# Mean squares of x from a token-major copy, one chunk ahead, in the projection stage of a decoder layer

## The chip, the cores and the metric

One Trainium2 chip; the program runs on its 8 cores at once, and no core talks to another. The metric is the device time of the slowest core, in microseconds (us). Cores 0 to 3 are one die, cores 4 to 7 the other. PE is the matrix engine, DVE the vector engine, ACT the scalar engine, POOL the GpSimd engine, SP the engine that only issues transfers here.

## The reference, cut to what matters

```
def rmsnorm(x, g):
    y = x * rsqrt(mean(x * x, axis=-1) + EPS)
    return y * g

h = rmsnorm(x, g_mix)          # x is (2048 tokens, 1024)
z = h @ w_in                   # gates, conv input, q, k, v, forget logits
...                            # conv mixer, forgetting attention, w_o, ConvFFN, final rmsnorm
```

Everything is float32. The layer that follows z (gated convolution, causal attention with a forget bias, output projection, gated MLP, final norm) is not touched by the change.

## The kernel before, in words

**Who computes what.** Each core owns 256 tokens of the output, and computes the keys and values of all tokens that those may see: x is placed so that the sequence ends with the core's own tokens, and zeros stand ahead of it. So all 8 cores run the same instructions on 2048 tokens.

**The stage.** `project` takes x channel-major (channels on partitions, tokens along the free dimension) in 4 chunks of 512 tokens. Each chunk is a tile `x_raw` of 8 channel blocks of 128 x 512. ACT writes x times the gain, rounded (`x_hi`), DVE the remainder (`x_lo`); weights are split the same way, by ACT (`high`) and POOL (`low`). Every product is three matmuls for each of 8 channel blocks: high x high, high x low, low x high. The products follow the list `OUTS`: in chunks 0 to 2, 4 key products (128 x 512, called k0 to k3 below) and then 8 value products (128 x 260, v4 to v11); in chunk 3 the values come first; behind them 4 query and 5 convolution products. They go to a ring of 6 PSUM banks: product n waits until bank n - 6 has been emptied (`bank_free`). Keys are emptied by DVE (times `rstd_row`), ACT (`k_hi`), POOL (`k_lo`), and two stores to DRAM issued by SP; values by ACT and DVE (times `rstd_col`) and one store for each 128 tokens. There are two buffers of either kind, so the third key waits for the first key's store.

**The norm.** The reciprocal root of the mean square, rstd, is not needed for the products, only for emptying them. Before the change, for chunk j: ACT squares `x_raw` in place (L573, two halves), DVE sums the 8 channel blocks (`x_sum`, L665) into `ssum`, PE multiplies by a matrix of ones (`sum_squares`, L484), so that each partition of a PSUM bank (`row_ps`) holds the row of sums, ACT takes the root (L579), DVE the reciprocal (L670): `rstd_row`. For the values, DVE masks the row by the identity (L677) and sums it (L680) into `rstd_col`, one number for each token, tokens on partitions. SP may load the next chunk of x only when `x_sum` has read the squares.

**The order of work.** All is written out by hand: each engine's instructions are one list, and wait on semaphores in that order. PE issues `sum_squares(j)` behind k3 in chunk 0 and behind the second product in chunks 1 to 3. The first two key products are interleaved (`first_products`).

**The start.** SP issues the loads of two key slabs and of x's first chunk, in pieces, then key slab 2, four small vectors, and the slabs 3 to 7 (3 is a key slab, 4 to 7 are the value weights) with a wait each: `w_raw` has 3 places, so slab s waits until POOL has split slab s - 3. ACT rounds slabs 2 and 3, squares x (L573), rounds slabs 4 to 7 (L194) and then takes the root.

Of the kernel before, what the change touches and what calls it, by code (L numbers as in the profile page):

```python
# [263 lines left out]
def project(nc, k, a, d, psum, slabs, conv):  # L264

    with ExitStack() as ctx:
# [13 lines left out]
        ssum = m.sb("ssum", [P, BANK])  # L280
        rms_row = m.sb("rms_row", [P, BANK])
# [27 lines left out]
        x_squared = m.sem("x_squared")  # L309
        ssum_ready = m.sem("ssum_ready")  # L310
        row_summed = m.sem("row_summed")
        rms_ready = m.sem("rms_ready")
        masked = m.sem("rstd_masked")
        rstd_ready = m.sem("rstd_ready")
# [54 lines left out]
        def _(sp):  # L369
            def load_x(j, piece):  # L370
                sp.dma_start(x_raw[:, 2 * piece:2 * piece + 2, :], a["x_chunks"][j, piece]) \
                    .then_inc(x_loaded[piece], DMA)
# [105 lines left out]
        def _(pe):  # L478
            def sum_squares(j):

                pe.wait_ge(ssum_ready, j + 1)
                if j >= 1:
                    pe.wait_ge(rms_ready, j)
                nc.tensor.matmul(row_ps, k["ones"][:, :], ssum[:, :], start=True, stop=True).then_inc(row_summed, 1)  # L484
# [52 lines left out]
            for n, key in enumerate(OUTS):  # L537
# [3 lines left out]
                if j < CHUNKS and i == (KT - 1 if j == 0 else 1):  # L541
                    sum_squares(j)
                if key == ("k", CHUNKS - 1, 1):
                    pe.wait_ge(consts_built, 1)
                    pe.wait_ge(gate_dve, 2)
                    pe.wait_ge(rms_ready, CHUNKS)
# [12 lines left out]
        def _(act):  # L559
# [10 lines left out]
            def x_square(j, half):  # L570
                cs = slice(4 * half, 4 * half + 4)
                act.wait_ge(x_split, C * j + 4 * half + 4)
                nc.scalar.activation(x_raw[:, cs, :], x_raw[:, cs, :], ACT.Square).then_inc(x_squared, 1)  # L573

            def root_mean_square(j):
                act.wait_ge(row_summed, j + 1)
                if j >= 1:
                    act.wait_ge(rstd_ready, 2 * j)
                nc.scalar.activation(rms_row[:, :], row_ps, ACT.Sqrt, bias=k["eps"][:, :],  # L579
                                     scale=1.0 / D).then_inc(rms_ready, 1)  # L580

# [7 lines left out]
            def value_high(key):  # L589
# [3 lines left out]
                act.wait_ge(rstd_ready, 2 * j + 2)  # L593
# [59 lines left out]
        def _(dve):  # L653
# [7 lines left out]
            def x_sum(j):  # L661
                dve.wait_ge(x_squared, 2 * (j + 1))
                if j >= 1:
                    dve.wait_ge(row_summed, j)
                v.tensor_reduce(ssum[:, :], x_raw[:, :, :].rearrange("p c t -> p t c"), AX.X,  # L665
                                ALU.add).then_inc(ssum_ready, 1)

            def reciprocals(j):
                dve.wait_ge(rms_ready, j + 1)
                v.reciprocal(rstd_row[:, j % 2, :], rms_row[:, :]).then_inc(rstd_ready, 1)  # L670
                dve.wait_ge(rstd_ready, 2 * j + 1)

            def columns(j):

                dve.wait_ge(consts_built, 1)
                diagonals = ssum[:, :].rearrange("p (t n) -> p t n", n=P)
                v.tensor_tensor(diagonals, rstd_row[:, j % 2, :].rearrange("p (t n) -> p t n", n=P),  # L677
                                k["ident"][:, :].unsqueeze(1).broadcast_to([P, TB, P]), ALU.mult).then_inc(masked, 1)
                dve.wait_ge(masked, j + 1)
                v.tensor_reduce(rstd_col[:, TB * j:TB * (j + 1)], diagonals, AX.X, ALU.add).then_inc(rstd_ready, 1)  # L680
                dve.wait_ge(rstd_ready, 2 * j + 2)

            def scale_key(key):
# [4 lines left out]
                if key[0] == "k":  # L688
                    v.tensor_tensor(k_f[:, n % 2, :], ring_bank(no), rstd_row[:, key[1] % 2, :],
# [57 lines left out]
            x_sum(0)  # L747
            dve.wait_ge(vectors_loaded, 4 * DMA)
            for n, key in enumerate(OUTS):
                j, i = n // PER_CHUNK, n % PER_CHUNK  # L750
                if i == 0 and j < CHUNKS:
                    reciprocals(j)
                    if j == last:
                        columns(j)
                    if j == last:
                        v.tensor_copy(conv.rstd[:, :], rstd_row[:, j % 2, own_cols]).then_inc(rstd_copied, 1)
                if j < last and i == KT - 1:
                    columns(j)
# [9 lines left out]
                if j + 1 < CHUNKS:  # L768
# [3 lines left out]
                    elif i == C + 2 + later // 2:  # L772
                        x_sum(j + 1)
# [1038 lines left out]
```

## Time and profile before

| | |
|---|---|
| median of 3 runs | 638.6 us (635.61, 638.6, 646.69) |
| span of the profiled execution, slowest core (4) | 640.3 us |
| spans of the 8 cores in it | 625.1 to 640.3 us |
| busy, core 4 | PE 91%, PE weight loads 86%, DVE 66%, ACT 48%, POOL 44% |
| DMA traffic, core 4 | 104.23 MB, mean 163 GB/s |
| projection stage | from 0 to about 239 us on core 4 |

The profiled execution lists its span, first to last instruction of the slowest core, and no other time. The span is 1.7 us over the median of the runs without a profile. All rows below are of this one execution, of core 4 where no other core is named. In them a matmul's start is exact and its end modelled; two matmuls in a row show the pace by their starts.

### The profile page before, as it was taken

The page shows a single profiled execution, that of the slowest core. Times are in us where ns is not written, and L with a number is a line of the kernel's source. Part 1 is how long each engine was busy: PE and PEld are TensorE (multiplying, and loading weights), DVE is VectorE, ACT ScalarE, POOL GpSimd, SP SyncE. Part 2 cuts the span into 40 slices and gives each one's busy share as a digit, 9 for nine tenths or more (in the row PEclk, how much of TensorE's full clock was granted, in tenths as well). Part 3 has the DMA queues.
Part 4 walks back from the last instruction along what each step waited for, and adds up shares of the span by engine and source line. Part 5 has one row for each costly group of instructions (what it writes and reads, how often), then busy time and mean ns, then how long its engine had stood idle before and what let it go on. Part 6 is the DMA issues. An engine that isn't in the chain of part 4 may idle for free. (4 is left out here: it accounts for less than half of the span.)

```text
span 640.3 us, 10969 instructions; the slowest of 8 cores (625.1 to 640.3 us)
## 1 busy us (share of the span) xinstructions
PE 584.6 (91%) x4244; PEld 550.1 (86%) x4244; DVE 424.2 (66%) x589; ACT 306.3 (48%) x500; POOL 280.5 (44%) x170
## 2 busy tenths in 40 slices
PE   7998799999899975899979998969999999999974
PEld 5798589899898975888978997959999999999974
DVE  2553655654824343687788976686887888877874
ACT  4634226026133333138957686545445454455543
POOL 3831020020007577417645563653566555665522
PEclk8998999999999987889989999989999999999997
DMA  7688276476347988997878970562455454565412
GB/s 221 179 186 143 94 194 134 131 137 136 93 172 109 169 206 207 216 248 173 193 173 188 238 189 13 203 214 79 163 192 183 179 189 151 189 191 172 164 34 67
DMA packets 48908, 104.23 MB, mean 163 GB/s; under 512 B 5404, under 2 KB 25532, under 8 KB 47164
## 3 DMA queue, kind: packets, MB, share of 16 engines
q1 hardware_dynamic: 48712, 103.52, 62.8%
q8 instruction: 34, 0.56, 0.4%
q14 instruction: 18, 0.15, 0.1%
q10 hardware_dynamic: 144, 0.00, 0.0%
HBM read 84.32 MB, written 19.19 MB: 162 GB/s over the span
## 5 line engine op out<-in xcount | busy, mean ns | idle before, releaser
L201 POOL TENSOR_TENSOR w_lo<-w_raw,w_hi 128x1024 fp32r<-128x1024 f32 (+1 forms) x72 | 179.9, 2513 | 158.1 <-ACT w_hi L194 158.1
L84 PE MATMUL psum<-h_hi,w_hi 128*128 128x258 f32 x352 | 103.2, 293 | 6.4 <-DVE h_lo L1661 5.8
L85 PE MATMUL psum<-h_lo,w_hi 128*128 128x258 f32 x352 | 100.1, 285 | 0.0
L86 PE MATMUL psum<-h_hi,w_lo 128*128 128x258 f32 x352 | 99.8, 284 | 0.0
L194 ACT ACTIVATE w_hi<-w_raw 128x1024 fp32r<-128x1024 f32 (+1 forms) x72 | 73.5, 1050 | 31.2 <-DMA w_raw<-in_w_own 12.7
L84 PEld LDWEIGHTS psum<-h_hi,w_hi 128*128 128x128 f32 x352 | 66.9, 190 | 11.1 <-DVE h_lo L1661 6.9
L84 PE MATMUL psum<-w_hi,x_hi 128*128 128x260 f32 x256 | 74.0, 289 | 2.4 <-DVE logits L704 2.4
L1021 POOL TENSOR_TENSOR p_lo<-p_sb,p_hi 128x516 fp32r<-128x516 f32 x37 | 49.2, 1337 | 54.8 <-ACT p_hi L1162 54.4
L86 PE MATMUL psum<-w_hi,x_lo 128*128 128x260 f32 x256 | 73.0, 285 | 0.0
L85 PE MATMUL psum<-w_lo,x_hi 128*128 128x260 f32 x256 | 72.8, 284 | 0.0
L472 POOL TENSOR_TENSOR k_lo<-k_f,k_hi 128x512 fp32r<-128x512 f32 (+1 forms) x20 | 23.7, 1186 | 104.7 <-ACT k_hi L587 104.7
L85 PEld LDWEIGHTS psum<-h_lo,w_hi 128*128 128x128 f32 x352 | 67.4, 191 | 0.1
L86 PEld LDWEIGHTS psum<-h_hi,w_lo 128*128 128x128 f32 x352 | 67.3, 191 | 0.0
L84 PE MATMUL psum<-x_hi,wk_hi 128*128 128x512 f32 x128 | 52.7, 412 | 3.1 <-DVE x_lo L658 3.0
L1156 ACT ACTIVATE p_sb<-psum 128x516 f32<-128x516 f32 x64 | 38.2, 597 | 33.3 <-PE psum L1074 29.6
L1532 PE MATMUL psum<-ff_hi,dn_hi 128*128 128x256 f32 x176 | 49.5, 281 | 4.5 <-DVE dn_lo L1699 4.5
L84 PEld LDWEIGHTS psum<-w_hi,x_hi 128*128 128x128 f32 x256 | 49.0, 191 | 3.2 <-DVE logits L704 2.9
L86 PE MATMUL psum<-x_hi,wk_lo 128*128 128x512 f32 x128 | 50.9, 398 | 0.0
L85 PE MATMUL psum<-x_lo,wk_hi 128*128 128x512 f32 x128 | 50.8, 397 | 0.0
L1242 DVE TENSOR_TENSOR run_max<-run_max,psum 128x516 f32<-128x516 f32 x56 | 38.6, 689 | 18.5 <-PE psum L1054 12.6
L85 PEld LDWEIGHTS psum<-w_lo,x_hi 128*128 128x128 f32 x256 | 48.9, 191 | 0.6 <-issue 0.5
L1534 PE MATMUL psum<-ff_lo,dn_hi 128*128 128x256 f32 x176 | 49.3, 280 | 0.0
(193 smaller groups left out, 1617.0 us busy)
## 6 DMA issues: line engine op xcount, KB each, us to landing
w_raw<-in_w_up SPq DMA_DIRECT2D x44, 512.0 KB, 4.4
dn_raw<-in_w_down SPq DMA_DIRECT2D x22, 512.0 KB, 3.7
v_d<-v_st SPq DMA_DIRECT2D x16, 512.0 KB, 4.6
w_raw<-in_w_own SPq DMA_DIRECT2D x16, 512.0 KB, 7.6
v_h<-v_d SPq DMA_DIRECT2D x8, 1024.0 KB, 8.4
x_raw<-in_x_chunks SPq DMA_DIRECT2D x15, 512.0 KB, 7.8
k_hi_d<-k_hi SPq DMA_DIRECT2D x16, 256.0 KB, 4.6
k_lo_d<-k_lo SPq DMA_DIRECT2D x16, 256.0 KB, 6.4
```

The source lines that it names most:

```text
L84: nc.tensor.matmul(out, l_hi, r_hi, start=start and n == 0, stop=False)
L85: nc.tensor.matmul(out, l_hi, r_lo, start=False, stop=False)
L86: last = nc.tensor.matmul(out, l_lo, r_hi, start=False, stop=stop and n == len(parts) - 1)
L194: self.nc.scalar.activation(hi, raw, ACT.Copy).then_inc(self.hi_ready, 1)
L201: self.nc.gpsimd.tensor_tensor(lo, raw, hi.bitcast(F32), ALU.subtract).then_inc(self.split, 1)
L472: g.tensor_tensor(k_lo[:, n % 2, cols], k_f[:, n % 2, cols], k_hi[:, n % 2, cols].bitcast(F32), ALU.subtract).then_inc(k_split, 1)
L1021: g.tensor_tensor(p_lo[:, n % SPLIT_RING, :, :], p_sb[:, n % P_RING, :, :], p_hi[:, n % SPLIT_RING, :, :].bitcast(F32), ALU.subtract).then ...
L1156: nc.scalar.activation(p_sb[:, n % P_RING, :, :], score_ps(n), ACT.Exp).then_inc(exp_done, 1)
L1242: v.tensor_tensor(run_max[:, :, :], run_max[:, :, :], first_ps, ALU.max).then_inc(maxed, 1)
L1532: nc.tensor.matmul(to, dn_hi[:, f % 2, cols], ff_hi[:, f % 2, :], start=f == 0 and c % 2 == 0, stop=False, skip_group_check=True)
L1534: nc.tensor.matmul(to, dn_hi[:, f % 2, cols], ff_lo[:, f % 2, :], start=False, stop=False, skip_group_check=True)
```

## The change

Three things change, all in `project`. (1) A second copy of x, token-major (128 tokens on partitions, 1024 channels), is loaded: 16 tiles of 128 x 1024 into two buffers `x_tok`, and ACT squares each with its accumulating output, which gives one sum for each token (`mean_sq`). (2) ACT takes the root of 4 columns, DVE the reciprocal of 128 x 4 (`rstd_col`), and lays it on a diagonal (`diagonals`, 128 x 512); PE multiplies the ones by it (`spread`), and ACT copies the bank to `rstd_row` (`take_row`). (3) The order: in chunk j the tiles of chunk j + 1 are squared behind products 1, 3, 6 and 8, DVE makes the diagonal behind product 9, PE spreads it behind product 10; for chunk 0 PE spreads behind k2. `x_raw` is no longer squared, so SP loads its next chunk when it has been split. The tiles of chunk 0 are loaded in front of slabs 3 and 5.

```
@@ block.sync
+            def load_tok(n):
+                if n >= 2:
+                    sp.wait_ge(tok_squared, n - 1)
+                sp.dma_start(x_tok[:, n % 2, :], a["x_tokens"][n]).then_inc(tok_loaded[n % 2], DMA)
             def load_x(j, piece):
+                if j >= 1:
+                    sp.wait_ge(x_split, C * (j - 1) + 2 * piece + 2)
...
             for s in range(RAW, KV_SLABS):
+                if s in (RAW, RAW + 2):
+                    for n in range(2):
+                        load_tok(s - RAW + n)
                 slabs.load(sp, s)
...
                 if j + 1 < CHUNKS:
-                    sp.wait_ge(ssum_ready, j + 1)
                     for piece in range(4):
                         load_x(j + 1, piece)
+                    for n in range(2):
+                        load_tok(TB * (j + 1) + n)
...
                         store_key(key)
+                        elif key[2] >= 2:
+                            load_tok(TB * (j + 1) + key[2])
@@ block.tensor
-            def sum_squares(j):
-                pe.wait_ge(ssum_ready, j + 1)
-                if j >= 1:
-                    pe.wait_ge(rms_ready, j)
-                nc.tensor.matmul(row_ps, k["ones"][:, :], ssum[:, :], start=True, stop=True).then_inc(row_summed, 1)
+            def spread(j):
+                pe.wait_ge(diag_ready, j + 1)
+                if j >= 1:
+                    pe.wait_ge(row_ready, j)
+                nc.tensor.matmul(row_ps, k["ones"][:, :], diagonals[:, :], start=True, stop=True).then_inc(row_spread, 1)
...
-                if j < CHUNKS and i == (KT - 1 if j == 0 else 1):
-                    sum_squares(j)
+                if key == ("k", 0, KT - 2):
+                    spread(0)
+                if j + 1 < CHUNKS and i == SPREAD_AFTER:          # PER_CHUNK - 2 = 10
+                    spread(j + 1)
@@ block.scalar
-            def x_square(j, half): ...
+            def tok_square(n):
+                act.wait_ge(tok_loaded[n % 2], DMA * (n // 2 + 1))
+                nc.scalar.activation(x_tok[:, n % 2, :], x_tok[:, n % 2, :], ACT.Square,
+                                     accum_out=mean_sq[:, n:n + 1]).then_inc(tok_squared, 1)
             def root_mean_square(j):
+                act.wait_ge(tok_squared, TB * (j + 1))
+                cols = slice(TB * j, TB * (j + 1))
+                nc.scalar.activation(rms_col[:, cols], mean_sq[:, cols], ACT.Sqrt, bias=k["eps"][:, :],
                                      scale=1.0 / D).then_inc(rms_ready, 1)
+            def take_row(j):
+                act.wait_ge(row_spread, j + 1)
+                if j >= 2:
+                    act.wait_ge(bank_free, PER_CHUNK * (j - 1))
+                nc.scalar.activation(rstd_row[:, j % 2, :], row_ps, ACT.Copy).then_inc(row_ready, 1)
...
             act.wait_ge(consts_set, 1)
-            x_square(0, 0)
-            x_square(0, 1)
             for s in range(K_SLABS, KV_SLABS):
-                slabs.high(act, s)
+                tok_square(s - K_SLABS)
+                if s % 2 == 1:
+                    slabs.high(act, s - 1)
+                    slabs.high(act, s)
+            root_mean_square(0)
...
                 if i == 0 and j < CHUNKS:
-                    root_mean_square(j)
+                    take_row(j)
...
-                    elif i < C + 2:
-                        x_square(j + 1, i - C)
+                    if i in TOK_AFTER:                            # (1, 3, 6, 8)
+                        tok_square(TB * (j + 1) + TOK_AFTER.index(i))
+                    if i == TOK_AFTER[-1]:
+                        root_mean_square(j + 1)
@@ block.vector
-            def x_sum(j): ...
-            def reciprocals(j): ...       (128 x 512)
-            def columns(j): ...
+            def reciprocals(j):
+                cols = slice(TB * j, TB * (j + 1))
+                dve.wait_ge(consts_built, 1)
+                dve.wait_ge(rms_ready, j + 1)
+                v.reciprocal(rstd_col[:, cols], rms_col[:, cols]).then_inc(col_ready, 1)
+                dve.wait_ge(col_ready, j + 1)
+                if j >= 1:
+                    dve.wait_ge(row_spread, j)
+                v.tensor_tensor(diagonals[:, :].rearrange("p (t n) -> p t n", n=P),
+                                k["ident"][:, :].unsqueeze(1).broadcast_to([P, TB, P]),
+                                rstd_col[:, cols].unsqueeze(2).broadcast_to([P, TB, P]), ALU.mult).then_inc(diag_ready, 1)
...
                 if key[0] == "k":
+                    dve.wait_ge(row_ready, key[1] + 1)
...
-            x_sum(0)
             dve.wait_ge(vectors_loaded, 4 * DMA)
+            reciprocals(0)
...
-                    elif i == C + 2 + later // 2:
-                        x_sum(j + 1)
+                    if i == TOK_AFTER[-1] + 1:
+                        reciprocals(j + 1)
```

## Rows read from the trace of the kernel before

**Rows 1.** The cores' spans and granted clocks; the slowest and one of the two fastest.
```profile
core 4: 640.3 us, clock 0.963
...
core 7: 625.1 us, clock 0.970
```

**Rows 2.** What PE waited for, 0 to 240 us: total, times, longest.
```profile
PE psum L484 <- DVE ssum L665: 6.6, 2, 4.2
...
PE psum L84 <- DVE logits L704: 2.4, 1, 2.4
```

**Rows 3.** Timeline of PE in order of time: start, duration, line; k3, values, the later chunks.
```profile
27.75 0.39 PE L84 MATMUL psum<-x_hi,wk_hi 128*128 128x512 f32 x1
...
33.20 1.02 PE L484 MATMUL psum<-ssum,ones 128*128 128x512 f32 x2
33.65 0.69 PE L84 MATMUL psum<-w_hi,x_hi 128*128 128x260 f32 x1
...
61.27 0.40 PE L84 MATMUL psum<-x_hi,wk_hi 128*128 128x512 f32 x1
...
77.66 1.27 PE L84 MATMUL psum<-x_hi,wk_hi 128*128 128x512 f32 x1
...
81.50 0.39 PE L86 MATMUL psum<-x_hi,wk_lo 128*128 128x512 f32 x1
...
90.60 0.28 PE L84 MATMUL psum<-w_hi,x_hi 128*128 128x260 f32 x1
...
113.56 0.40 PE L84 MATMUL psum<-x_hi,wk_hi 128*128 128x512 f32 x1
...
136.22 0.28 PE L84 MATMUL psum<-w_hi,x_hi 128*128 128x260 f32 x1
...
167.51 1.12 PE L484 MATMUL psum<-ssum,ones 128*128 128x512 f32 x2 [2.43 <-DVE ssum L665]
...
185.70 0.40 PE L84 MATMUL psum<-x_hi,wk_hi 128*128 128x512 f32 x1
```

**Rows 4.** Timeline of ACT, 18 to 40 us: start, duration, idle before and its releaser.
```profile
19.30 1.06 ACT L194 ACTIVATE wk_hi<-w_raw 128x1024 fp32r<-128x1024 f32 x1 [0.66 <-DMA w_raw<-in_w_k]
20.27 3.70 ACT L573 ACTIVATE x_raw<-x_raw 128x2048 f32<-128x2048 f32 x2
...
32.30 1.08 ACT L194 ACTIVATE w_hi<-w_raw 128x1040 fp32r<-128x1040 f32 x1 [1.85 <-DMA w_raw<-in_w_v]
33.39 1.28 ACT L579 ACT_TABLE_LOAD   x1
34.69 0.69 ACT L579 ACTIVATE rms_row<-psum,eps 128x512 f32<-128x512 f32 x1
```

**Rows 5.** Transfers of the value slabs issued before 60 us: count, size, median us to landing.
```profile
w_raw<-in_w_v SPq DMA_DIRECT2D x4, 520.0 KB, 5.5
```

**Rows 6.** Busy time by engine, granted clock, DMA share, GB/s, 8 to 16 us.
```profile
8.00:16.00 8.00, 6.82 (x23) 5.06 (x24) 4.14 (x6) 4.87 (x8) 3.41 (x3) 0.79 0.91 266
```

**Rows 7.** Timeline of POOL: the split of slab 4.
```profile
25.01 2.45 POOL L201 TENSOR_TENSOR w_lo<-w_raw,w_hi 128x1040 fp32r<-128x1040 f32 x1 [1.39 <-ACT w_hi L194]
```

**Rows 8.** Groups of instructions by line and form, 0 to 190 us: count, busy us, mean ns.
```profile
L665 DVE TENSOR_REDUCE ssum<-x_raw 128x512 f32<-128x4096 f32 x4 | 29.8, 7448 | 5.3 <-ACT x_raw L573 5.3
...
L658 DVE SCALAR_TENSOR_TENSOR x_lo<-x_raw,g_mix,x_hi 128x512 fp32r<-128x512 f32 x32 | 28.4, 897 | 27.7 <-ACT x_hi L567 27.7
...
L700 DVE SCALAR_TENSOR_TENSOR v_st<-psum,rstd_col,v_st 128x256 fp32r<-128x256 f32 x32 | 15.3, 479 | 37.3 <-ACT v_st L597 37.3
...
L597 ACT ACTIVATE v_st<-psum,rstd_col 128x256 fp32r<-128x256 f32 x32 | 14.3, 469 | 32.4 <-DMA v_d<-v_st 20.9 <-PE psum L86 6.5 <-DVE rstd_col L680 4.9
L670 DVE RECIPROCAL rstd_row<-rms_row 128x512 f32<-128x512 f32 x4 | 13.4, 3353 | 13.2 <-ACT rms_row L579 13.2
...
L704 DVE SCALAR_TENSOR_TENSOR logits<-psum,rstd_col,b_f 128x4 f32<-128x4 f32 x32 | 6.9, 215 | 0.0
...
L677 DVE TENSOR_TENSOR ssum<-rstd_row,ident 128x512 f32<-128x512 f32 x4 | 2.7, 682 | 0.0
```

**Rows 9.** The value stores, 0 to 200 us: landing times, all 16.
```profile
DMA to landing us min/median/max: 2.6/4.6/7.5
```

More of the change, by code:

```diff
@@ L264, in project @@
 def project(nc, k, a, d, psum, slabs, conv):
+    TOK_AFTER = (1, 3, 6, 8)
+    SPREAD_AFTER = PER_CHUNK - 2
     with ExitStack() as ctx:
@@ L279, in project @@
         pad_bias = m.sb("pad_bias", [P, T])
-        ssum = m.sb("ssum", [P, BANK])
-        rms_row = m.sb("rms_row", [P, BANK])
+        x_tok = m.sb("x_tok", [P, 2, D])
+        mean_sq = m.sb("mean_sq", [P, T])
+        rms_col = m.sb("rms_col", [P, T])
+        diagonals = m.sb("rstd_diagonals", [P, BANK])
         rstd_row = m.sb("rstd_row", [P, 2, BANK])
@@ L308, in project @@
         x_split = m.sem("x_split")
-        x_squared = m.sem("x_squared")
-        ssum_ready = m.sem("ssum_ready")
-        row_summed = m.sem("row_summed")
+        tok_loaded = m.sems("tok_loaded", 2)
+        tok_squared = m.sem("tok_squared")
         rms_ready = m.sem("rms_ready")
-        masked = m.sem("rstd_masked")
-        rstd_ready = m.sem("rstd_ready")
+        col_ready = m.sem("rstd_col_ready")
+        diag_ready = m.sem("rstd_diag_ready")
+        row_spread = m.sem("row_spread")
+        row_ready = m.sem("rstd_row_ready")
         bank_free = m.sem("bank_free")
@@ L545, in _ @@
                     pe.wait_ge(gate_dve, 2)
-                    pe.wait_ge(rms_ready, CHUNKS)
+                    pe.wait_ge(row_ready, CHUNKS)
                     flat = gate[0][:, :, :].rearrange("p h t -> p (h t)")
@@ L592, in value_high @@
                 act.wait_ge(projected, NO[key] + 1)
-                act.wait_ge(rstd_ready, 2 * j + 2)
+                act.wait_ge(col_ready, j + 1)
                 if n >= 2:
@@ L659, in x_low @@
                                        x_hi[:, j % 2, c, :].bitcast(F32), ALU.mult, ALU.subtract).then_inc(x_split, 1)
-            def x_sum(j):
-                dve.wait_ge(x_squared, 2 * (j + 1))
-                if j >= 1:
[L664 to L681, printed above, removed]
+            def reciprocals(j):
[4 more added lines that the diff above has]
+                dve.wait_ge(col_ready, j + 1)
+                if j >= 1:
+                    dve.wait_ge(row_spread, j)
+                v.tensor_tensor(diagonals[:, :].rearrange("p (t n) -> p t n", n=P),
+                                k["ident"][:, :].unsqueeze(1).broadcast_to([P, TB, P]),
+                                rstd_col[:, cols].unsqueeze(2).broadcast_to([P, TB, P]), ALU.mult).then_inc(diag_ready, 1)
             def scale_key(key):
@@ L746, in _ @@
                 x_low(0, c)
-            x_sum(0)
             dve.wait_ge(vectors_loaded, 4 * DMA)
+            reciprocals(0)
             for n, key in enumerate(OUTS):
                 j, i = n // PER_CHUNK, n % PER_CHUNK
-                if i == 0 and j < CHUNKS:
-                    reciprocals(j)
+                if i == 0:
                     if j == last:
-                        columns(j)
-                    if j == last:
+                        dve.wait_ge(row_ready, CHUNKS)
                         v.tensor_copy(conv.rstd[:, :], rstd_row[:, j % 2, own_cols]).then_inc(rstd_copied, 1)
-                if j < last and i == KT - 1:
-                    columns(j)
                 if key[0] == "v":
@@ L1797 @@
         in_maps.append(shared | {
+            "x_tokens": placed.reshape(T, P, D),
             "x_chunks": np.ascontiguousarray(parts.transpose(0, 2, 4, 3, 1)),
@@ L1802 @@
         })
-    nc = bacc.Bacc("TRN2", target_bir_lowering=False, num_devices=1)
+    nc = bacc.Bacc("TRN2", target_bir_lowering=False, num_devices=1, dynamic_dma_scratch_size=1024)
     args = {n: nc.dram_tensor(f"in_{n}", v.shape, F32, kind="ExternalInput").ap() for n, v in in_maps[0].items()}
```

7 lines of the change are left out of this document (removed).

## The prediction

> **What bounds the kernel now.** I read the list of cores first: the slowest, core 4, spans 640.3 us, core 7 only 625.1 [rows 1]. The instructions are identical, so 15 us between cores are waits, not work. The busy table says PE 91%, so what the change can win is PE's idle time in this stage and the slow matmuls behind it. The view of waits says what PE lacked there: 6.6 us for `ssum`, 2.4 us for an emptied bank (`logits`) [rows 2]. Then I took PE's timeline and measured stretches that do the same work [rows 3]:
> - Keys of a chunk and their sum: chunk 2 takes 136.22 - 113.56 = 22.66 us without a wait, chunk 1 takes 90.60 - 61.27 = 29.33. Loss 6.67: `x_sum` (7.4 us on DVE [rows 8]) comes behind the last values, PE stands before its sum, and restarts slowly.
> - Values of a chunk: chunk 1 takes 113.56 - 90.60 = 22.96, chunk 0 takes 61.27 - 33.65 = 27.62. Loss 4.66: keys are emptied late, because rstd is late, so the ring runs full.
> - Chunk 3: PE waits 2.43 for `ssum` in the middle of its values.
> Together **13.8 us**. All three go through a late rstd or the long reduction. After the stage nothing is touched.
>
> **The change, part by part.**
>
> *Removed on DVE.* For each chunk the reduction (7448 ns) and the reciprocal of 128x512 (3353), with one masked sum; added is a reciprocal of 128x4, for which the nearest row is the 128x4 operation at 215, and a diagonal of 128x512 at 682 [rows 8]. DVE has slack from here on; nothing of it lies on the path but the 0.22 and 0.68 where PE waits for the diagonal.
>
> *Removed on ACT.* Two squares of 128x2048, 3.70 us a chunk [rows 4]; added are four of 128x1024 with the sum, a tiny root and a copy of a bank (0.69 by the old root [rows 4]). The accumulating square has no row: from below it costs a quarter of 3.70, 0.93; from above I allow 1.3, as a sum written out by itself could cost no less than a tiny operation more (0.22) over the 1.06 of the 128x1024 copy. I take 1.06, the row of the same size. In chunks 1 to 3 this lies beside PE's 44 us a chunk and costs nothing; that cover is gone in chunk 0.
>
> *Later chunks.* Behind the change rstd of chunk j + 1 is there before its keys, SP's next x isn't held by `ssum_ready`, and SP reaches it when the last value of chunk j - 1 is stored. So I take the whole 13.8 back. The four 128x512 sums of 0.45 (33.65 - 33.20 [rows 3]) are kept, only elsewhere. Moved past the queues: SP issues two tiles behind the x pieces, and one each behind the stores of k2 and k3, with waits for squares that ACT does three products earlier or more; who is queued behind them are the value stores, priced under the slower rival.
>
> *Chunk 0, the price.* `spread(0)` stands on PE behind k2, so k3 can't start before the diagonal is there. Before, k3 starts at 27.75 [rows 3] and needs no rstd. The diagonal needs ACT's root, and that stands behind the rounding of slab 7. Before, that rounding ends at 33.39 [rows 4]. Now the way to it is longer, step by step:
> - Slab 3 is rounded at 19.30, when it lands [rows 4]. Two tiles, 1.05 MB, are now queued ahead of it, in a stretch that moves 266 GB/s at a share of 0.91 [rows 6]: between 0 and 3.9 us. The queue is nearly full, so I take 3.9: 23.2.
> - Round it (1.06), square tiles 0 and 1 (2.1), round slab 4 (1.06): 27.4.
> - SP issues tiles 2 and 3 only behind the first two squares, at 25.3 and 26.4, and slab 5 behind them, at 26.9. A slab takes 5.5 to land [rows 5]; of the two tiles ahead between none and both (3.9) count. One, 2.0: slab 5 is there at 34.4.
> - Round slab 5 (1.08), square tiles 2 and 3 (2.1), round slabs 6 and 7 (2.1): 39.7. Slab 7 isn't later: slab 4 is split by 27.4 + 2.45 [rows 7], and 5.5 later it is there, 35.4.
> - Table load 1.28, as before [rows 4], a 128x4 root 0.2, reciprocal 0.22, diagonal 0.68, the spread's own matmul 0.45: k3 starts at **42.6**.
> With every low bound (no delay by tiles, squares of 0.93) the same sum gives 36.1, with every high one 45.4.
> So k3 is later by 42.6 - 27.75 = 14.85, less 0.45, as that matmul stood behind k3 before. And PE comes back slowly: behind the idle time at 77 us the eight steps from 77.66 to 81.50 took 3.84 us against 1.82 at the full pace of 5.45 us for 24 (27.75 to 33.20) [rows 3], so 2.0 more. In that restart starts of 0.43 us apart, against 0.23, are the level of 1.2 GHz instead of 2.4. Price: **16.4 us** (9.9 to 19.2). The key slabs are in by then, and the value slabs too, so no second stall follows. The keys' emptying starts only behind the spread, about 3 us later than before, but PE's values are 16 us later, so the ring has more room than it had.
>
> *Sum.* 640.3 + 16.4 - 13.8 = 642.9 against the profiled span; the median of the runs is 1.7 lower, so **641**. Core 7, even if it had nothing to win, would come to 625.1 + 16.4 = 641.5 and not pass core 4. The cores should end closer together than before.
>
> **The rivals.**
>
> *The slabs come quickly (chance 0.2).* If queued tiles hardly delay a slab, k3 starts at 36.1 and core 4 ends at 640.3 + 9.9 - 13.8 = 636.4, or 634.7 on the median. For it: between 16 and 33 us the queue isn't full, as slabs wait for their places. Against it: a lone slab took 5.5 us all the same [rows 5]. The Trainium skill, "DMA: Bandwidth & Descriptors", section "Anatomy of one DMA", gives a transfer about 2.0 us and its bytes at 436 GB/s, 3.2 us for a slab by my estimate; the trace's 5.5 doesn't agree.
>
> *The stall isn't there (0.04).* If the diagonal were ready when k2 ends, nothing is paid: 640.3 - 13.8 = 626.5, or 624.8 on the median, faster by 2.2%. Against it stands the written order: the root is behind slab 7, whose rounding ended 5.6 us behind k3's start even without tiles.
>
> *Slower: the spread waits for stores in every chunk (0.08).* PE's spread behind product 10 now needs DVE behind product 9 and ACT's root behind v8, and v8 is rounded into the buffer of the first value store. From a chunk's first value, that store is issued at 7.0 (two products of 2.87, 0.47 + 0.48 [rows 8], issue) and PE is at its spread at 20.1. From landing to diagonal there are 0.47 + 1.06 + 0.2 + 0.47 + 0.48 + 0.22 + 0.90 + 0.22 + 0.68 = 4.7 [rows 8]. So it decides when a store lands later than 8.4 us after issue. The slowest took 7.5, the median 4.6 [rows 9]; a tile ahead adds 2.0, both 3.9. With the slowest and both: 3.0 of wait and 2.0 of restart, three times, 15.0: 657.9, or 656.2 on the median, slower by 2.8%.
>
> **How the numbers follow.** Forecast 0.68, at 641. A measurement of this kernel can tell about 2% from no change, that is 625.8 to 651.4. Below it lies only the second rival's best: faster 0.04. Above it the third rival, and what a price over 19.2 would add: slower 0.10. Within: 0.86. The bounds of the price alone give 634.7 to 644; the runs of before differ by more than that, so the range is 631 to 651. It leaves out the two small rivals.
>
> **What would show it.** Right: PE idle from 27.7 for 8 to 17 us, released by DVE's diagonal, k3 behind it at the low clock for some matmuls; ACT's root of 128x4 directly behind slab 7 and a table load; no wait of PE for `ssum` anywhere; values of chunk 0 in about 23 us; keys of chunk 1 in about 22; the first key of chunk 3 at about 188 on all cores, which lie within some 6 us of each other. A slab 5 landing before 31 makes the first rival right. Idle time before the spreads of chunks 1 to 3, with ACT waiting for `v_d`, makes the third right. I would be wrong altogether if k3 starts near 28, or if time appears behind 240 us, where nothing was changed.

## The result, and the profile after

The changed kernel takes **657.5 us** (median of 4 runs, 653.1 to 660.9) against 639.5 for the kernel before on the same chip (median of 4): a ratio of **1.0237**, 95% interval 1.0194 to 1.0279. So it is slower, clear of the noise; whether by more than 2% the interval leaves open. I had forecast 641, a range of 631 to 651, and 0.10 for slower by over 2%. In the profiled execution the slowest two cores, core 4 and the fastest have these spans:

```profile
core 0: 652.5 us, clock 0.951
core 1: 655.5 us, clock 0.954
...
core 4: 646.0 us, clock 0.953
...
core 7: 643.5 us, clock 0.958
```

Core 4, on which the whole sum was worked out, went from 640.3 [rows 1] to 646.0. Core 1 went from 625.1 to 655.5 and is now the last. So the question is what cores 0 and 1 paid that core 4 did not.

PE's timeline of core 1, in the columns of [rows 3]; the bracket is the idle time before the instruction and who ended it:

```profile
46.80 2.08 PE L503 MATMUL psum<-rstd_diagonals,ones 128*128 128x512 f32 x2 [18.81 <-DVE rstd_diagonals L699]
47.89 1.42 PE L84 MATMUL psum<-x_hi,wk_hi 128*128 128x512 f32 x1
49.10 0.63 PE L85 MATMUL psum<-x_lo,wk_hi 128*128 128x512 f32 x1
49.53 0.63 PE L86 MATMUL psum<-x_hi,wk_lo 128*128 128x512 f32 x1
...
56.21 0.28 PE L84 MATMUL psum<-w_hi,x_hi 128*128 128x260 f32 x1
...
82.99 2.07 PE L503 MATMUL psum<-rstd_diagonals,ones 128*128 128x512 f32 x2 [6.54 <-DVE rstd_diagonals L699]
...
88.78 0.40 PE L84 MATMUL psum<-x_hi,wk_hi 128*128 128x512 f32 x1
...
110.56 0.28 PE L84 MATMUL psum<-w_hi,x_hi 128*128 128x260 f32 x1
...
136.23 0.40 PE L84 MATMUL psum<-x_hi,wk_hi 128*128 128x512 f32 x1
...
204.78 0.40 PE L84 MATMUL psum<-x_hi,wk_hi 128*128 128x512 f32 x1
```

Two waits are to be seen, one of 18.8 us before the first spread and one of 6.5 before the second, and behind each a restart at half pace (0.43 between two starts at 49.1 and 49.5). The same core in the kernel before: values of chunk 0, keys and values of chunk 1, keys of chunk 2, keys of chunk 3.

```profile
32.73 0.69 PE L84 MATMUL psum<-w_hi,x_hi 128*128 128x260 f32 x1
...
56.09 0.40 PE L84 MATMUL psum<-x_hi,wk_hi 128*128 128x512 f32 x1
...
81.02 0.28 PE L84 MATMUL psum<-w_hi,x_hi 128*128 128x260 f32 x1
...
103.97 0.40 PE L84 MATMUL psum<-x_hi,wk_hi 128*128 128x512 f32 x1
...
173.75 0.40 PE L84 MATMUL psum<-x_hi,wk_hi 128*128 128x512 f32 x1
```

Its stretches were 23.4 (values of chunk 0), 24.9 (keys of chunk 1) and 22.9 (values of chunk 1). Now the values start at 56.21, 23.5 later; they take 88.78 - 56.21 = 32.6, 9.2 more; the keys of chunk 1 take 21.8, 3.1 less; the next values 25.7, 2.7 more (a spread and 1.6 of wait); from there to the keys of chunk 3 it is 1.2 less. Together chunk 3's keys start 31.0 later, and the span grew by 30.4. So the whole change lies ahead of chunk 3's keys, as it should, and core 1 had only some 4 us to win where it paid 35.

Core 4 for comparison, the same view:

```profile
43.05 2.07 PE L503 MATMUL psum<-rstd_diagonals,ones 128*128 128x512 f32 x2 [16.02 <-DVE rstd_diagonals L699]
44.14 1.41 PE L84 MATMUL psum<-x_hi,wk_hi 128*128 128x512 f32 x1
...
51.07 0.28 PE L84 MATMUL psum<-w_hi,x_hi 128*128 128x260 f32 x1
...
75.31 0.40 PE L84 MATMUL psum<-x_hi,wk_hi 128*128 128x512 f32 x1
...
189.45 0.40 PE L84 MATMUL psum<-x_hi,wk_hi 128*128 128x512 f32 x1
```

The values start 17.4 later than in [rows 3], chunk 3's keys 3.75 later: 13.7 us were won in between, against the 13.8 forecast. There was no wait before its second spread. On the eight cores the values start 17.4 (core 4) to 23.5 us later (core 1).

**Why the first diagonal is late.** ACT's timeline on core 1 (start, duration, idle before), to be held against [rows 4]:

```profile
24.97 1.06 ACT L194 ACTIVATE wk_hi<-w_raw 128x1024 fp32r<-128x1024 f32 x1 [5.60 <-DMA w_raw<-in_w_k]
25.94 1.04 ACT L593 ACTIVATE x_tok<-x_tok 128x1024 f32<-128x1024 f32 x1
26.89 0.19 ACT L593 ACTIVATION_READ_ACCUMULATOR x_tok<-x_tok 128x1 f32 x1
...
37.30 1.07 ACT L194 ACTIVATE w_hi<-w_raw 128x1040 fp32r<-128x1040 f32 x1 [8.23 <-DMA w_raw<-in_w_v]
...
43.85 0.30 ACT L599 ACTIVATE rms_col<-mean_sq,eps 128x4 f32<-128x4 f32 x1
```

Slab 3 is rounded at 24.97 instead of 18.91 in the kernel before on this core (for core 4 I had 23.2), slab 5 at 37.30 (I had 34.4). The root is there at 44.2. Then DVE and, beside it, POOL:

```profile
44.28 0.18 DVE L695 RECIPROCAL rstd_col<-rms_col 128x4 f32<-128x4 f32 x1 [25.46 <-ACT rms_col L599]
44.49 2.26 DVE L699 TENSOR_TENSOR rstd_diagonals<-ident,rstd_col 128x512 f32<-128x512 f32 x1
```

```profile
41.49 4.71 POOL L201 TENSOR_TENSOR w_lo<-w_raw,w_hi 128x1040 fp32r<-128x1040 f32 x2 [0.65 <-ACT w_hi L194]
```

The diagonal, 0.69 in each later chunk, took 2.26 here. POOL's split of slab 7 runs until 46.20, and the diagonal ends 0.55 behind it. So it is on all eight cores: the first diagonal took 1.05 to 2.26, and ended 0.54 to 0.56 behind POOL's split wherever that ended. The Trainium skill, "SBUF — State Buffer", section "Who interferes with whom", says that a vector instruction with two SBUF inputs contends with a GpSimd instruction that reads SBUF, because they share a port pair. The trace agrees: both of the diagonal's inputs and both of the split's lie in SBUF, and the diagonal ended 0.55 us behind the split.

**Why the second spread waits on core 1.** ACT again, and the landing times of all value stores that core 1 issued before 100 us, in the changed kernel and then in the kernel before:

```profile
71.77 1.06 ACT L593 ACTIVATE x_tok<-x_tok 128x1024 f32<-128x1024 f32 x1 [4.11 <-DMA x_tok<-in_x_tokens]
...
78.61 0.47 ACT L623 ACTIVATE v_st<-psum,rstd_col 128x256 fp32r<-128x256 f32 x1 [4.72 <-DMA v_d<-v_st]
```

```profile
DMA to landing us min/median/max: 2.6/5.3/11.7
```

```profile
DMA to landing us min/median/max: 2.6/3.1/4.6
```

The first value store, issued at 66.8, lands 11.7 us later; v8 is rounded into its buffer behind it, and the third tile's square stood in ACT's list before v8 and waited 4.1 for its tile. This is the mechanism of the slower rival. Before, the slowest store took 4.6 on this core, and 7.5 on core 4 [rows 9].

### The profile page after: what moved, and what is told of

The parts are those of the page before. It is cut to its first block and busy times, and to the rows that moved or that the text cites. A ratio compares the mean times of both kernels' runs of the same rounds, so it can differ in the third digit from the quotient of the medians.

```text
span 655.5 us, 11007 instructions; the slowest of 8 cores (643.5 to 655.5 us)
## 1 busy us (share of the span) xinstructions
PE 583.4 (89%) x4244; PEld 548.1 (84%) x4244; DVE 387.1 (59%) x581; ACT 311.3 (47%) x528; POOL 281.6 (43%) x170
## 5 line engine op out<-in xcount | busy, mean ns | idle before, releaser
L84 PEld LDWEIGHTS psum<-h_hi,w_hi 128*128 128x128 f32 x352 | 67.0, 190 | 10.8 <-DVE h_lo L1678 6.9
L1038 POOL TENSOR_TENSOR p_lo<-p_sb,p_hi 128x516 fp32r<-128x516 f32 x37 | 49.5, 1344 | 51.1 <-ACT p_hi L1179 50.8
L721 DVE SCALAR_TENSOR_TENSOR v_st<-psum,rstd_col,v_st 128x256 fp32r<-128x256 f32 x32 | 15.5, 483 | 68.0 <-ACT v_st L623 67.8
L1549 PE MATMUL psum<-ff_hi,dn_hi 128*128 128x256 f32 x176 | 49.5, 281 | 4.4 <-DVE dn_lo L1716 4.4
```

The costliest lines, as they stand in the source:

```text
L84: nc.tensor.matmul(out, l_hi, r_hi, start=start and n == 0, stop=False)
L1038: g.tensor_tensor(p_lo[:, n % SPLIT_RING, :, :], p_sb[:, n % P_RING, :, :], p_hi[:, n % SPLIT_RING, :, :].bitcast(F32), ALU.subtract).then ...
L1549: nc.tensor.matmul(to, dn_hi[:, f % 2, cols], ff_hi[:, f % 2, :], start=f == 0 and c % 2 == 0, stop=False, skip_group_check=True)
```

## The experiments

Each kernel was timed beside the kernel before on the same chip; "ratio" is to the kernel before. The changed kernel's own is 1.0237. The "first" and the "second" wait are PE's idle times before the spreads of chunk 0 and chunk 1.

### The first spread behind k3 instead of k2

```
-                if key == ("k", 0, KT - 2):
+                if key == ("k", 0, KT - 1):
                     spread(0)
```

> The changed kernel with one line moved: PE issues the spread of chunk 0 behind k3 instead of behind k2. Theory A (the place in PE's list makes PE idle though k3 needs no rstd): the diagonal is ready at the same moment, some 47 us on the slow cores, but k3's 5.5 us now lie in the idle time of 18 to 19 us, which shrinks to about 13, and the slowest core ends 5 to 7 us earlier, about 651, a ratio to the kernel before of 1.015. Theory B (the 8.4 MB of added traffic slows the whole stage, the place does not matter): less than 2 us gained.

Measured: 1.0218 (1.0155 to 1.0282), no gain that can be told. PE on core 1:

```profile
45.04 1.22 PE L503 MATMUL psum<-rstd_diagonals,ones 128*128 128x512 f32 x1 [11.10 <-DVE rstd_diagonals L699]
...
80.17 2.08 PE L503 MATMUL psum<-rstd_diagonals,ones 128*128 128x512 f32 x2 [11.60 <-DVE rstd_diagonals L699]
```

The first wait shrank by 7.7 as theory A said, on all cores (16 to 19 us became 9 to 12), and the second grew from 6.5 to 11.6. From the first spread to the second there are 35.1 us here and 36.2 in the changed kernel. So on this core that stretch is not paced by PE (on core 4 of the changed kernel, which did not wait, it took 28.4): it is the time from the first diagonal until the keys and six values of chunk 0 are emptied. Theory A's mechanism held and its price did not; theory B's price came out for another reason.

### The later spreads in their own chunk

```
-                if j + 1 < CHUNKS and i == SPREAD_AFTER:
-                    spread(j + 1)
+                if 1 <= j < CHUNKS and i == 0:
+                    spread(j)
```

> The changed kernel with the spreads of chunks 1 to 3 moved on PE from behind product 10 of the chunk before to behind the first product of their own chunk; chunk 0 as changed. Theory A (PE's early spread waits for ACT's root, and that behind v8 for the first value store to land): the idle time of 6.5 us of cores 0 and 1 at 76 to 83 us and the 1.5 us at 75 us of others are gone, and the restart with them; the slowest core ends 7 to 9 us earlier, about 649, the cores lie closer together. Rival C: the ring is full by then anyway, because the emptying waits for the same stores, and PE idles as long a little later: gain under 2 us.

Measured: 1.0125 (1.0075 to 1.0176). PE on core 0:

```profile
45.83 2.08 PE L503 MATMUL psum<-rstd_diagonals,ones 128*128 128x512 f32 x2 [17.53 <-DVE rstd_diagonals L699]
...
82.70 1.02 PE L503 MATMUL psum<-rstd_diagonals,ones 128*128 128x512 f32 x2
```

The second wait is gone on every core, nothing took its place (behind the first spread PE waited for nothing on any core up to 100 us), and the gain is 1.1%, or 7 us; the two intervals do not overlap. Theory A holds, rival C falls: the ring of 6 banks still had room.

### Both moves

> The changed kernel with both moves at once: the spread of chunk 0 behind k3, those of chunks 1 to 3 behind the first product of their own chunk. Alone the first move gave nothing, as PE then waited 8 to 11.6 us before the next spread, and the second gave 1.1%. Theory A with D (the first move had only handed its gain to the next wait): now both count, PE idles 11 us before the first spread and not before the second, 5 us less than the second move alone, ratio about 1.005. Rival F: the full ring takes the place of the second spread, PE waits for an emptied bank in chunk 0's values for the 5 us, ratio 1.0125 as before.

Measured: 1.0096 (1.0054 to 1.0138). PE on core 7:

```profile
47.40 1.22 PE L503 MATMUL psum<-rstd_diagonals,ones 128*128 128x512 f32 x1 [12.24 <-DVE rstd_diagonals L699]
```

The first wait is 9 to 13 us, there is no second on any core, and the rival's wait of 5 us for a bank did not come. On cores 0, 3 and 5 PE waited 0.9 to 1.4 us for POOL's split of k3's slab, as k3 now comes earlier. But between the two kernels with late spreads only 0.3% is left, less than both intervals. Chunk 3's keys started at 187.7 to 193.5 us with one move and at 182.5 to 189.8 with both. So the gain of k3 can be read in the traces, and the timed runs can't settle its size.

### Chunk 0's tiles left out

```
-                if s in (RAW, RAW + 2):
-                    for n in range(2):
-                        load_tok(s - RAW + n)
...
-                tok_square(s - K_SLABS)
```

> The changed kernel without the loads and squares of chunk 0's four tiles; the mean squares of chunk 0 are a constant set by POOL, so the output is not the reference's. ACT's root still stands behind slab 7. Theory A, in two parts: the part of the idle time that is due to the tiles in the slabs' chain goes (slab 3 rounded at about 20, slab 5 at about 27, the root at about 35, k3 at about 39 instead of 46 to 48: 8 to 9 us less), and the part due to the written order stays, an idle time of PE of 9 to 11 us. Slowest core about 648. If the tiles cost no more than I had put into the sum (T 42.6 against about 38 without), only 4 to 5 us are gained. Theory B: the gain is that of a quarter of the traffic, some 4 us, spread over the stage.

Measured: 1.0022 (0.9983 to 1.0061). Core 0, ACT, then the value slabs' transfers (count, size, median us to landing), then PE:

```profile
32.78 1.07 ACT L194 ACTIVATE w_hi<-w_raw 128x1040 fp32r<-128x1040 f32 x1 [3.35 <-DMA w_raw<-in_w_v]
...
35.16 0.30 ACT L597 ACTIVATE rms_col<-mean_sq,eps 128x4 f32<-128x4 f32 x1
```

```profile
w_raw<-in_w_v SPq DMA_DIRECT2D x4, 520.0 KB, 5.2
```

```profile
36.90 2.07 PE L500 MATMUL psum<-rstd_diagonals,ones 128*128 128x512 f32 x2 [8.48 <-DVE rstd_diagonals L696]
...
72.69 2.08 PE L500 MATMUL psum<-rstd_diagonals,ones 128*128 128x512 f32 x2 [7.55 <-DVE rstd_diagonals L696]
```

This splits the first wait in two halves as theory A had it: 16 to 19 us became 6.3 to 9.8. What is left is the written order, the root behind slab 7; what is gone is the tiles' share, some 9 us, and the kernel is level with the one before. The second wait, 5 to 7.6 us, stays on the two slowest cores.

### Chunk 0's tiles small

> The changed kernel, in which only chunk 0's four tiles are small: 64 of 1024 columns are loaded, ACT takes the absolute value of the whole tile (set once by POOL) instead of the square, so rstd of chunk 0 is not the reference's. All waits and their order are as in the changed kernel: SP's two later tiles still wait for ACT's squares, slab 5 stands behind them, PE's spread behind k2. It splits the 9 to 10 us by which leaving the tiles out brought the first diagonal forward. Theory T (the 2.1 MB queued ahead of slabs 3 and 5 do it: a value slab lands in 10 us instead of 5.5): PE's first idle time falls from 16 to 19 us to 9 to 12, the ratio to about 1.010. Theory W (SP's wait for the squares in front of slab 5 does it): the idle time stays above 14 us.

The edit loads 64 of 1024 columns for n < 4. Measured: 1.0209 (1.0099 to 1.0319). PE on core 2, the slowest, where a value slab landed in 7.5 us (median):

```profile
40.55 2.08 PE L504 MATMUL psum<-rstd_diagonals,ones 128*128 128x512 f32 x2 [13.18 <-DVE rstd_diagonals L700]
...
75.68 2.08 PE L504 MATMUL psum<-rstd_diagonals,ones 128*128 128x512 f32 x2 [6.51 <-DVE rstd_diagonals L700]
```

The first wait fell to 10.3 to 14.0 us. By the mean of the eight cores it went from 17.8 to 12.5, and without tiles to 8.2. So of the 9 us, traffic is about 5; about 4 are the squares in ACT's list and SP's wait for them ahead of slab 5, which no run here takes apart. Neither theory T nor W alone. The time did not follow: cores 0 and 5 ended at 634.7 and 634.1 us, but cores 2, 3 and 6 waited 4.4 to 6.5 us at the second spread and ended at 645.6 to 651.4. The slowest core is the one that is caught there. From the first spread to the second core 2 took 35.1 us, as with the late diagonal: an earlier diagonal alone doesn't take that wait away.

### The tiles of chunks 1 to 3 small

> The changed kernel, in which the 12 tiles of chunks 1 to 3 are loaded only in their first 64 of 1024 columns (32 KB instead of 512 KB) and ACT takes the absolute value of the whole tile instead of the square, at the same size; rstd of chunks 1 to 3 is therefore not the reference's. Instructions, waits and their order are the same; only the traffic of the tiles in these chunks goes. Theory D (the keys' and values' emptying after the first diagonal is paced by the landing of stores, and the tiles in the same queue make them land later): the waits of PE before the spread behind product 10 of chunk 0, 1.5 to 6.7 us on six of the eight cores, shrink to under 1.5 us, the slowest core ends 4 to 8 us earlier. Theory E (the chain itself from the diagonal to v9 is too long, whatever the traffic: 27 us of PE work against a chain of copies, splits and stores with two buffers): waits of 3 us or more stay on some cores and the time stays within 3 us.

The edit is the same for n >= 4. Measured: 1.0183 (1.0123 to 1.0243). PE on core 7, the slowest:

```profile
45.13 2.08 PE L504 MATMUL psum<-rstd_diagonals,ones 128*128 128x512 f32 x2 [16.62 <-DVE rstd_diagonals L700]
...
76.29 1.19 PE L504 MATMUL psum<-rstd_diagonals,ones 128*128 128x512 f32 x2 [2.21 <-DVE rstd_diagonals L700]
```

The second wait is 0 to 2.7 us on all cores instead of 0 to 6.7, so tiles in the queue are most of it (theory D), but it isn't gone: four cores keep 0.9 to 2.7 us, three of them over the 1.5 that the theory allowed. The ratio's interval overlaps that of the changed kernel, so the time gained isn't shown.

### Chunk 0 as before, tiles from chunk 1 on

PE's sum, root and reciprocal of the row and the masked columns for chunk 0; chunks 1 to 3 by tiles, with the later spreads in their own chunk:

```
+                if j < CHUNKS and i == (KT - 1 if j == 0 else 0):
+                    spread(j)          # j == 0: ones times DVE's sum of squares
...
+            x_sum()
             dve.wait_ge(vectors_loaded, 4 * DMA)
-            reciprocals(0)
```

> Chunk 0 gets its rstd as in the kernel before (squares in place, DVE's sum, PE's ones behind k3, root and reciprocal of the row, masked columns); chunks 1 to 3 by tiles and diagonal, each spread behind the first product of its chunk. Theory A: the start is that of the kernel before (k3 at about 27.5, no idle time of 18 us), and of the 13.8 us that were to be won on the slowest core the 6.7 of chunk 1 and the 2.4 of chunk 3 come, the 4.7 in the values of chunk 0 may not: about 630, ratio 0.985. Theory B (the added traffic, 6.3 MB here, costs by itself): stores land later, the ring runs full in chunk 0's values, and the time is that of the kernel before or more.

Measured: 0.9933 (0.9879 to 0.9987). The start is that of the kernel before on all cores. What PE waited for between 20 and 100 us on core 3, one of the two slowest, and ACT there:

```profile
PE psum L84 <- DVE logits L755: 4.3, 1, 4.3
PE psum L84 <- DVE x_lo L700: 4.2, 2, 3.5
```

```profile
63.34 1.06 ACT L596 ACTIVATE x_tok<-x_tok 128x1024 f32<-128x1024 f32 x1 [4.47 <-DMA x_tok<-in_x_tokens]
...
70.13 0.47 ACT L637 ACTIVATE v_st<-psum,rstd_col 128x256 fp32r<-128x256 f32 x1 [4.67 <-DMA v_d<-v_st]
```

Theory A's gain came to less than half of its size: the 6.7 of chunk 1 was partly eaten by chunk 0, where the ring ran full longer than before (1.0 to 5.1 us on six cores, before 0.5 to 2.4 on four), and by waits for `x_lo` of up to 3.5 us.

### The same with small tiles

> The kernel with chunk 0 as before and tiles at their old places in the queue, but each tile loaded only in 64 of 1024 columns and ACT's absolute value in place of the square (POOL sets the tiles once at the start); rstd of chunks 1 to 3 is not the reference's. It bounds what the tiles' traffic costs once the start is as before. Theory D: PE's waits for an emptied bank in chunk 0's values (1.0 to 5.1 us on six cores with full tiles) fall to those of the kernel before, and the ratio is 0.980 to 0.987. Theory E: the same waits and ratio as with full tiles, 0.993.

Measured: 0.987 (0.9816 to 0.9924), spans of 616.5 to 629.0 us. The wait for an emptied bank is left on cores 2 and 3 (2.3 and 2.2), 0.4 on core 6 and nowhere else. So the tiles' traffic costs this kernel about 0.6% (the intervals overlap, so the size isn't shown). Without it the form gives 1.3%, near the 9.1 us, or 1.4%, that it could win in chunks 1 and 3. The 4.7 us of chunk 0's values it was not to win, as its chunk 0 is that of the kernel before.

### Three other orders

Two tiles of the next chunk behind all key stores and two behind the second value store, squared behind products 7, 8, 10 and 11:

> Chunk 0 as in the kernel before, chunks 1 to 3 by tiles, as in the run that gave 0.993; new: the tiles of the next chunk are loaded behind the stores of all four keys (two of them) and behind the second value store (two), are squared behind products 7, 8, 10 and 11, and the diagonal is made behind product 11; PE spreads it behind the first product of the next chunk. Theory D (tiles queued ahead of key stores delay them, so the ring ran full in chunk 0's values by 1 to 5 us and x of chunk 1 was split late): these waits shrink to what the kernel before has, 0.5 to 2.4 us, and the time falls by another 3 to 6 us, ratio 0.985 to 0.989. Theory E (the place of the tiles in the queue does not matter): ratio stays at 0.993.

Measured: 1.0042 (1.0004 to 1.008), worse than the 0.9933 of the first order; the intervals do not overlap. PE on core 2:

```profile
55.29 0.39 PE L84 MATMUL psum<-w_hi,x_hi 128*128 128x260 f32 x1 [2.41 <-DVE logits L757]
...
70.86 0.80 PE L84 MATMUL psum<-x_hi,wk_hi 128*128 128x512 f32 x1 [3.95 <-DVE x_lo L702]
...
78.54 2.07 PE L510 MATMUL psum<-rstd_diagonals,ones 128*128 128x512 f32 x2 [4.63 <-DVE rstd_diagonals L731]
```

The bank wait on core 2 fell from 5.1 to 2.4 us (on cores 6 and 7 it grew to 2.7), and two others came on all eight cores: x of chunk 1 split late (2.8 to 5.2 us), and the diagonal too late for its place (3.7 to 5.7). The place of the tiles does matter, so theory E falls, and so does theory D's ratio: I had left out what stands behind the new waits.

Tiles behind the store of k1 and behind value stores, spread behind the second product, x of chunk 1 split earlier:

> Chunk 0 as in the kernel before; tiles of the next chunk loaded behind the store of k1 (two) and behind the first and the second value store (one each), squared behind products 2, 3, 9 and 11; the diagonal behind product 11, PE's spread behind the second product of its own chunk, where the sum stood before; and the splits of x for chunk 1 on DVE two products earlier. Against the run with 0.993 it should take away three waits: keys' stores of chunk 0 are no longer behind two tiles (PE's wait for an emptied bank there 1 to 5 us), ACT's x for chunk 1 is no longer behind a square whose tile is late (0.6 to 3.5 us), and against the run with 1.004 the spread has 10.9 us from the last value instead of 5.5, enough for a diagonal that came 4.6 us too late there. Ratio 0.983 to 0.990. If instead the stage is held by the traffic alone, wherever it lies, 0.993 again.

Measured: 1.0007 (0.9957 to 1.0058). On core 1, PE, then ACT:

```profile
55.40 0.58 PE L84 MATMUL psum<-w_hi,x_hi 128*128 128x260 f32 x1 [4.96 <-DVE k_f L741]
```

```profile
50.78 0.63 ACT L628 ACTIVATE k_hi<-k_f 128x512 fp32r<-128x512 f32 x1 [5.43 <-DMA k_lo_d<-k_lo]
56.36 1.06 ACT L597 ACTIVATE x_tok<-x_tok 128x1024 f32<-128x1024 f32 x1 [4.33 <-DMA x_tok<-in_x_tokens]
```

The waits at 64 to 79 us are gone on every core. But ACT now waits 5.4 us for a key's store and 4.3 for a tile before k3's rounding, and PE 2 to 5 us for the bank of a key. Neither the 0.983 to 0.990 came nor, by the interval, 0.993 again.

The first form with the third square behind product 7 and the earlier splits:

> The kernel with chunk 0 as before and tiles at the change's places in the queue (0.993), with two orders altered so that x of chunk 1 does not stand behind a late tile or store: the third square behind product 7 instead of 6, where ACT's last x copy is already done, and DVE's splits of chunk 1's x behind products 0 to 7 instead of 2 to 9. Theory H (PE's waits of 0.6 to 3.5 us for x_lo at 64 to 74 us are in-order waits of ACT and DVE, and nothing takes their place): these waits go and the ratio falls to 0.988 to 0.991. Theory K (in chunk 0 every wait removed is handed to the next, as the stores pace the emptying): PE waits as long for an emptied bank or at k0 of chunk 1, ratio 0.993 to 1.000.

Measured: 0.9969 (0.993 to 1.0008). No wait for `x_lo` on any core; PE's waits for a bank in chunk 0 are 2.2 to 4.7 us on all eight. That is theory K: the waits were handed on. Its interval overlaps that of the first order, so which of the two is faster isn't shown.

The kernel before with the early splits alone:

> The kernel before the change with one line changed: DVE splits the x of chunk 1 behind products 0 to 7 instead of 2 to 9 (the sum of squares stays where it is). It shows how much of the reordered kernel's gain is that line alone. PE's waits for x of chunk 1 in the kernel before are 0.7 and 1.2 us on two cores, and the wait for the sum (2.0 to 4.2 us) does not hang on this line, so: within 0.3%, ratio 0.997 to 1.002.

Measured: 0.9981 (0.9938 to 1.0024), the ratio as expected. The waits are not: PE waits 1.6 to 3.5 us for a key's bank on every core, the same handing over, and the wait for the sum, which was not to hang on this line, falls from 2.0 to 4.2 us to 2.1 or less.

## Why the prediction was wrong, step by step

**The gain.** 13.8 us on core 4: right, 13.7 measured, and each of its three parts within 0.5 us of the forecast when the spreads are counted where they now stand. The step that failed is that it was put against the slowest core's time as if the others could only follow: "Core 7, even if it had nothing to win, would come to 641.5 and not pass core 4". It gave those cores my estimate of the first price alone. Core 1 paid 23.5 by the start of its values and 9.2 in them. By my own terms it would have come to 625.1 + 16.4 - 4.4 = 637.1; it came to 655.5. The 18.4 us are 7.1 of the first price, 9.2 in the values of chunk 0 and 2.7 in those of chunk 1, less 0.6 behind the keys of chunk 3. It is the first failed step, and it is why a nearly right sum for core 4 (642.9 against 646.0, of which 2.0 is behind chunk 3) missed the kernel's time by 16.

**The price of chunk 0.** The mechanism was right: PE stands behind k2 for the diagonal, the root stands behind slab 7, the tiles hold up slabs 3 and 5. The term was mis-sized: k3 at 44.1 to 48.1 instead of 42.6, beyond my highest bound on seven of eight cores. On core 1, where it came 5.3 late: slab 3's rounding 1.8 late, slab 5's 2.9 late in all (a value slab took 9.4 to land as the median, and I had added only one tile to 5.5); the diagonal 1.6 longer, because POOL was splitting slab 7; the spread 1.09 at the low clock instead of 0.45. The restart, for which I had 2.0, took 2.9 on core 1: 24 matmuls from 47.89 to 56.21 in 8.3 us against 5.5. On the eight cores it cost 1.4 to 2.9, and it doesn't go by the length of the wait: 1.5 and 1.4 on cores 4 and 6, whose waits were 16.0 and 18.5. What differs is how long the low clock lasted: two gaps of 0.41 to 0.43 us behind the first matmul on either of them, nine on core 1.

**The square.** I had 1.06 for a tile. The square takes 1.04 and the read of its sum 0.19 as an instruction of its own, but they overlap: from one square's start to the next, at 25.94 and 26.98 on core 1, there are 1.04 us. No part of the miss.

**The slower rival.** I gave it 0.08 and needed the slowest store with both tiles, 11.4 us, in three chunks. On core 1 the first store took 11.7, in one chunk, and it cost 6.5 and a restart there; cores 0, 2, 3, 6 and 7 waited 1.5 to 6.7 in that place, cores 4 and 5 0.1 at most, and later chunks 1.6 at most.

Its mechanism was right on all eight cores: those two are the only ones whose slowest store landed within 8.4 us of issue (8.4 and 8.0; the others 10.3 to 11.7), which is the bound the rival gave. And its sum, 7.0 for the issue and 8.4 for the landing, gives the size. On core 1 the store was issued 10.6 us behind the first value and landed 11.7 later: 6.9 over, 6.5 measured. On every core the same sum comes within 0.6 us of the wait.

The step that failed is the chance: I took the slowest landing of core 4 of the kernel before as a rare end, while the change itself moves more traffic ahead of that store: on core 1 SP issues four key stores and two tiles between 61.2 and 66.0 us and the value store at 66.8, behind them. The run with small tiles in chunks 1 to 3, in which the second wait fell to 2.7 us at most, shows that the tiles are most of it. It also left out that the keys' emptying starts with the diagonal, so a later diagonal makes the second wait longer: the 35 to 36 us between the two spreads hardly moved when k3 was put ahead of the first. "The ring has more room than it had" was right (PE waited for no bank in chunk 0), and beside the point, since the spread no longer goes by the ring.

**The rest.** No wait for `ssum` and keys of chunk 1 in 21.8 us on all cores: as forecast. Behind the start of chunk 3's keys the cores took from 4.2 us less to 2.0 more, 0.9 less on the average: no cost appeared there, as forecast. The values of chunk 0 took 24.2 to 32.6 us and not about 23, the first key of chunk 3 came at 189.5 to 204.8 and not at about 188, and the cores did not end within 6 us but within 12.

**The estimate in the first rival.** Its 3.2 us for a slab stand on a fit that the Trainium skill, "DMA: Bandwidth & Descriptors", section "Anatomy of one DMA", gives for transfers that GpSimd issues. SP issues the slabs here. Without tiles they took 3.7 to 5.5 us, the medians of the eight cores, and with them 8.0 to 10.8, so the slabs did not come quickly.

What stays open: how the slow cores come by their late stores in one execution and not in another. In the changed kernel cores 0 and 1 were caught, in the kernel with small tiles in chunk 0 cores 2, 3 and 6.

The best form found keeps the old way for chunk 0 and takes tiles from chunk 1 on: 0.9933 of the kernel before, 0.9879 to 0.9987. It beats both, the kernel before by little, and its interval overlaps those of the two last orders above, so best is said of this set of runs only.

## What to carry to other kernels

Where an early preparation is moved into an engine's in-order list, work out what that engine would have done meanwhile, and the emptying chain that its result starts, on every core and not on the slowest alone: a core with no slack to win pays the full price and becomes the last. A wait taken away in a stage whose stores pace it can be handed to the next place in the list, as with k3 moved ahead, or can be gone, as with the later spreads moved; look at the next place before you count the gain. Bulk transfers for later use, queued ahead of loads or stores that something waits for now, cost those their landing time.

## What the runs showed of the hardware

- A value slab of 520 KB landed in 3.7 to 5.5 us without tiles in the queue (medians of the eight cores; 5.5 on core 4 [rows 5]) and in 8.0 to 10.8 with tiles of 512 KB ahead of and beside it, 2.5 to 6.6 us later on the same core. The Trainium skill, "DMA: Bandwidth & Descriptors", section "Queues, rings and completion order", says that each DMA engine takes descriptors in ring order, and that the write which signals completion lands only after that engine's earlier writes. The trace agrees as far as it goes: what is issued behind two tiles signals later. Whether the order or the shared bandwidth makes it so, no run here separates.
- A vector operation on two SBUF inputs took 1.05 to 2.26 us beside a GpSimd split and ended 0.54 to 0.56 us behind it on eight cores; it took 0.69 without.
- The first product's matmul behind a spread took longer to the next start even where PE had not waited: 0.52 us against 0.12 for 260 columns, on core 4 at 72.0 us. Behind an idle time of 18.8 us it took 1.21 for 512 columns, and starts of 0.43 us followed, twice the 0.23 of the full clock. Why the first is longer, no run here shows.
- ACT's accumulated sum is fetched by an instruction of its own, 0.19 us, which overlaps the next square: 1.04 us from square to square.
